# Decode attention of a hybrid decoder step: rotary keys of pages 4 to 7 in another row group, and another order of a pair's score products

## The chip, the cores and the metric

One core of a Trainium2 chip. The metric is the device time of one launch in microseconds (us). The kernel before needs 1447.38 us (median of 3 runs, 1442.13 to 1447.43).

## The reference, cut to what matters

The program is one inference step of a 2-layer decoder for 512 prompt tokens and for 8 sample sequences of 8 new tokens each, which have 1024 cached positions in 8 pages of 128. Each layer has three token mixers (a linear recurrence, latent attention with 8 heads, gated linear attention) and a mixture of 32 experts. The change lies in the latent attention of the samples, whose scores are a sum of two products, one over the 128 latent channels and one over the 32 rotary channels:

```python
s = (jnp.einsum('bqhr,bkr->bhqk', qa, ckv) + jnp.einsum('bqhr,bkr->bhqk', qp, kpe)).astype(F32) * scale
s = jnp.where(k_pos[None, :] <= qpos[:, None], s, -jnp.inf)
p = jax.nn.softmax(s, axis=-1).astype(ckv.dtype)
return jnp.einsum('bhqk,bkr->bqhr', p, ckv)
```

For a sample there are 8 x 8 = 64 rows (head and new token) and 1024 + 8 keys (the 8 new ones are taken out of all 64 new tokens with a mask).

## The kernel before

Everything is float32. TensorE (PE) multiplies a stationary operand, at most 128 rows by 128 columns, with up to 512 moving columns, and writes one of eight PSUM banks; a float32 product shows in the trace as two LDWEIGHTS and two MATMUL records, called two passes below. A stationary operand of 64 columns fills half of the columns of the array, one of 32 rows a quarter of its rows.

Per layer, after the input products, one written-out loop over ATT_STEPS = 36 steps (L1895 to L1955) sets the order of PE's work. In each step stand a score product of the prompt (L1902, L1903), transposes of probabilities (L1908), the offset sums of the gated linear attention (L1787, L1793), and in steps 14, 19, 24 and 29 `sample_scores(p)` (L1806 to L1825) for the p-th pair of samples; three steps later `sample_values(p)` (L1827 to L1849), three more later `sample_turn(p)`. VectorE (DVE), ScalarE (ACT) and GpSimd (POOL) have loops over the same steps in the same order. Each engine runs its own queue in order.

Every use of a PSUM bank is a key in one list (`psum_plan`, L154), and banks go round in the order of the list. `begin` (L362) waits until the last user of the bank has read it, `done` marks it full, `take` waits for full, `give` marks it read.

`sample_scores(p)` fills three banks: k = 0 with pages 0 to 3 (512 keys), k = 1 with pages 4 to 7, k = 2 with the 64 new tokens. The two samples of the pair, b2 = 0 and 1, lie in PSUM partitions 0 to 63 and 64 to 127, so their products use different halves of PE's columns. For each bank in turn come two products over the 128 latent channels (L1814), then two over the 32 rotary channels (L1818); bank 2 has two mask products besides (L1823). The rotary queries `qp` and the new rotary keys `kpeT` are there four times, once in every group of 32 partitions. The cached rotary keys `kpg` lie once, in the 32 partitions of their pair (L557), for all eight pages.

After that DVE's `sample_max(p)` (L1379) takes the maximum of each bank (L1382, three instructions), combines them (L1384), and goes on in the next step with the maximum of a prompt score (L1410). ACT takes the exponentials in the next step (L1019 for the prompt, L972 for the sample), and its copies (L982) feed `sample_values`. SyncE issues the loads of the pages (L545 to L559), two pairs ahead.

Of the kernel before, what the change touches and what calls it, by code (L numbers as in the profile page):

```python
# [23 lines left out]
DEPTH, D, SEQ, NB, NQ = 2, 1024, 512, 8, 8  # L24
NS = NB * NQ
T = SEQ + NS
# [3 lines left out]
PAGE, NPAGE = 128, 8  # L30
HEADS, NOPE, ROPE, VH = 8, 64, 32, 64
# [46 lines left out]
M_CAUSAL, M_SAMPLE, M_ID, M_TRI, M_ONE = 0, 128, 384, 512, 640  # L78
# [130 lines left out]
def hybrid_step(nc, a, o):  # L209
# [5 lines left out]
    with ExitStack() as ctx:  # L215
        def sb(name, shape, dt=F32):
            return ctx.enter_context(nc.sbuf_tensor(name, shape, dt))
# [6 lines left out]
        mask = sb("mask", [P, M_END], BF16)  # L224
# [25 lines left out]
        idb = mask[:, M_ID:M_ID + P]  # L250
        trib, oneb = mask[:, M_TRI:M_TRI + P], mask[:, M_ONE:M_ONE + P]

        def cut(region, at, *dims):
            n = int(np.prod(dims))
            v = region[:, at:at + n]
            if len(dims) == 1:
                return v
            names = "abcd"[:len(dims)]
            return v.rearrange(f"p ({' '.join(names)}) -> p {' '.join(names)}",
                               **{k: d for k, d in zip(names, dims)})  # L260
# [21 lines left out]
        kpeT = cut(re, 3776, T)  # L282
# [8 lines left out]
        qas = cut(re, 2304, NB, 64)  # L291
# [3 lines left out]
        qp = cut(re, 13056, NB, 64)  # L295
# [23 lines left out]
        outC = gtmp  # L319
        pg = [cut(rg, 4096, 2, NPAGE, 2 * P), cut(rb, 0, 2, NPAGE, 2 * P)]  # L320
        kpg = cut(rg, 8192, 2, NPAGE, P)
        CKV, CKVT = slice(0, P), slice(P, 2 * P)
        sprob, sprob_new = cut(rg, 10240, 1024), cut(re, 2944, NS)
        spT, spT_new = cut(rg, 11264, 8, P), cut(re, 3008, P)
# [37 lines left out]
        def begin(pe, L, key):  # L362

            b, n = place[key]
            if L * uses[b] + n > 0:
                pe.wait_ge(read[b], L * uses[b] + n)
            return bank[b]

        def done(ins, key):
            ins.then_inc(full[place[key][0]], 1)  # L370
# [114 lines left out]
        def _(sp):  # L485
# [30 lines left out]
            for L in range(DEPTH):  # L516
# [28 lines left out]
                for p in range(4):  # L545
                    page = [sp.value_load(pages[0:1, col:col + 1], min_val=0, max_val=a["cache"].shape[1] - 1)
                            for col in range(2 * p * NPAGE, 2 * (p + 1) * NPAGE)]
                    if p == 0:
                        take(sp, L, ("inter", 2))
                        sp.wait_ge(S["gla_out"], 32 * (L + 1))  # L550
                    if p > 1:
                        take(sp, L, ("sv", p - 2))
                    for n in range(2 * NPAGE):
                        sp.dma_start(pg[p % 2][:, n // NPAGE, n % NPAGE, :],
                                     a["cache"][L, bass.ds(page[n], 1)].rearrange("a p n -> (a p) n")) \
                            .then_inc(page_in[p % 2], 16)
                        sp.dma_start(kpg[ROPE * p:ROPE * (p + 1), n // NPAGE, n % NPAGE, :],  # L557
                                     a["cache_kpe"][L, bass.ds(page[n], 1)].rearrange("a p n -> (a p) n")) \
                            .then_inc(kpage_in[p % 2], 16)  # L559
                sp.wait_ge(S["out_c"], L + 1)  # L560
# [61 lines left out]
                for n in range(2 * TT):  # L622
                    t, k = n // 2, n % 2
# [1020 lines left out]
        def _(pe):  # L1644
            mm, tr = nc.tensor.matmul, nc.tensor.transpose
# [13 lines left out]
            for L in range(DEPTH):  # L1659
# [19 lines left out]
                for m, h in z_steps():  # L1679
                    n = Z_ORDER.index(m)  # L1680
# [6 lines left out]
                    bk = begin(pe, L, ("z", m, h))  # L1687
                    for k in range(KT):
                        ins = mm(bk[:mrows, 0:HALF], win[:, n % 4, k, :mrows], hT[:, k, cols],  # L1689
                                 start=k == 0, stop=k == KT - 1)  # L1690
# [8 lines left out]
                    if m == Z_X + 1:  # L1699
                        pe.wait_ge(S["sq_ready"], 6 * (L + 1))  # L1700
                        for h, cols in enumerate(halves):
                            bk = begin(pe, L, ("qsum", h))
                            mm(bk[:, 0:HALF], ones, sq[:, 0, cols], start=True, stop=False)
                            done(mm(bk[:, 0:HALF], ones, sq[:, 1, cols], start=False, stop=True), ("qsum", h))
                        for h, cols in enumerate(halves):
                            bk = begin(pe, L, ("kvsum", h))
                            done(mm(bk[:, 0:HALF], ones, sq[:, 2, cols], start=True, stop=True), ("kvsum", h))
                        for h, cols in enumerate(halves):
                            after(pe, L, ("z", Z_PE, h))
                            bk = begin(pe, L, ("kr", h))  # L1710
# [3 lines left out]
                    if m == Z_Y + 1:  # L1714
# [5 lines left out]
                        for hd in range(HEADS):  # L1720
                            for h, cols in enumerate(halves):
                                bk = begin(pe, L, ("q", hd, h))
                                for k in range(2):
                                    ins = mm(bk[:, 0:HALF], wq[:, k, hd * P:(hd + 1) * P], cq[:, k, cols],  # L1724
                                             start=k == 0, stop=k == 1)
# [4 lines left out]
                        for h, cols in enumerate(halves):  # L1730
                            bk = begin(pe, L, ("alpha", h))
                            done(mm(bk[:, 0:HALF], wa2[64:80, :], gaT[64:80, cols], start=True, stop=True), ("alpha", h))
                        pe.wait_ge(S["uk_in"], 32 * (L + 1))
                        for p in range(4):
                            bk = begin(pe, L, ("kn", p))
                            done(mm(bk[:, :], uk[:, p * P:(p + 1) * P], ckvT[:, 0:SEQ], start=True, stop=True), ("kn", p))

                    if m == Z_GV + 1:
                        for n in range(3):
                            bk = begin(pe, L, ("vtok", n))  # L1740
                            for i in range(2 if n < 2 else 1):
                                t = 2 * n + i
                                r = rows_of(t)
                                for j in range(2):
                                    after(pe, L, ("z", Z_GV + j, 1))
                                    ins = tr(bk[:r, i * 256 + j * P:i * 256 + (j + 1) * P], gv[:, j, t * P:t * P + r],
                                             ident)
                            done(ins, ("vtok", n))
                pe.wait_ge(S["kd_ready"], L + 1)
                bk = begin(pe, L, ("ktok", 0))  # L1750
                for t in range(4):
                    ins = tr(bk[:, t * P:(t + 1) * P], kd[:, t * P:(t + 1) * P], ident)
                done(ins, ("ktok", 0))
                bk = begin(pe, L, ("ktok", 1))
# [51 lines left out]
                def sample_scores(p):  # L1806
                    pe.wait_ge(page_in[p % 2], 16 * 2 * NPAGE * (2 * L + p // 2 + 1))
                    pe.wait_ge(kpage_in[p % 2], 16 * 2 * NPAGE * (2 * L + p // 2 + 1))
                    rows = slice(ROPE * p, ROPE * (p + 1))
                    for k in range(3):  # L1810
                        bk = begin(pe, L, ("ss", p, k))
                        n = 512 if k < 2 else NS
                        for b2 in range(2):
                            mm(bk[64 * b2:64 * b2 + 64, 0:n], qas[:, 2 * p + b2, :],  # L1814
                               pg[p % 2][:, b2, 4 * k:4 * k + 4, CKVT] if k < 2 else ckvT[:, SEQ:T],
                               start=True, stop=False)
                        for b2 in range(2):
                            ins = mm(bk[64 * b2:64 * b2 + 64, 0:n], qp[rows, 2 * p + b2, :],  # L1818
                                     kpg[rows, b2, 4 * k:4 * k + 4, :] if k < 2 else kpeT[rows, SEQ:T],
                                     start=False, stop=k < 2)  # L1820
                        if k == 2:
                            for b2 in range(2):
                                ins = mm(bk[64 * b2:64 * b2 + 64, 0:n], idb[:, 64 * b2:64 * b2 + 64],  # L1823
                                         mask[:, M_SAMPLE + p * NS:M_SAMPLE + (p + 1) * NS], start=False, stop=True)
                        done(ins, ("ss", p, k))  # L1825

                def sample_values(p):  # L1827
                    for k in range(3):
# [66 lines left out]
                for s in range(ATT_STEPS):  # L1895
                    for key in attention_order(s):
                        kind, hd = key[0], key[1]
                        bk = begin(pe, L, key)
                        if kind == "s":
                            i = key[2]  # L1900
                            n = (i + 1) * P
                            mm(bk[:, 0:n], qt[:, hd, i * P:n], kt[:, hd, 0:n], start=True, stop=False)  # L1902
                            ins = mm(bk[:, i * P:n], idb, mask[:, M_CAUSAL:M_CAUSAL + P], start=False, stop=True)  # L1903
                        elif kind == "pt":
                            i = key[2]
                            after(pe, L, ("s", hd, i))
                            for j in range(i + 1):
                                ins = tr(bk[:, j * P:(j + 1) * P], prob[:, (4 * hd + i) % 2, j * P:(j + 1) * P], ident)  # L1908
                        elif kind == "rs":
                            pe.wait_ge(S["rs_ready"], 4 * L + hd + 1)  # L1910
                            for i in range(4):
                                for n in range(2):
                                    c = 8 * (hd % 2) + 4 * n + i
                                    ins = mm(bk[VH * n:VH * (n + 1), i * P:(i + 1) * P],
                                             rsums[:, c:c + 1].to_broadcast([P, VH]), ident, start=True, stop=True)
                        else:
# [4 lines left out]
                            for i in range(4):  # L1921
                                for j in range(i + 1):
                                    for n in (2 * hd, 2 * hd + 1):
                                        ins = mm(bk[VH * (n % 2):VH * (n % 2 + 1), i * P:(i + 1) * P],  # L1924
                                                 vt[:, j, n * VH:(n + 1) * VH], pT[n % 3][:, i * (i + 1) // 2 + j, :],
                                                 start=j == 0, stop=j == i)
# [32 lines left out]
                bk = begin(pe, L, ("uvs",))  # L1959
                for hd in range(HEADS):  # L1960
                    ins = mm(bk[64 * (hd % 2):64 * (hd % 2) + 64, NS * (hd // 2):NS * (hd // 2 + 1)],
                             uv[:, hd * VH:(hd + 1) * VH], qas[:, :, NQ * hd:NQ * (hd + 1)], start=True, stop=True)
# [32 lines left out]
                bk = begin(pe, L, ("wos",))  # L1995
                for i, k in enumerate(MERGE_ORDER):
                    for n in range(2):
                        ins = mm(bk[NS * n:NS * (n + 1), :], merged[k][:, SEQ:T], wout[n][:, k, :],
                                 start=i == 0, stop=i == 7)
                done(ins, ("wos",))  # L2000
                pe.wait_ge(S["router_in"], 32 * (L + 1))
                for n, t in enumerate(ROWS_ORDER[:4]):
                    bk = begin(pe, L, ("wo", 1, n))
# [18 lines left out]
                for part in range(2):  # L2022
                    after(pe, L, ("lt", part))
                    for t in range(3 * part, min(3 * part + 3, TT)):
                        r = rows_of(t)
                        ins = mm(logits[:r, 36 * t:36 * t + 36], lgT[:, t * P:t * P + r],
                                 cst[:, C_PAIR:C_PAIR + 36], start=True, stop=True)
# [3 lines left out]
                bk = begin(pe, L, ("rank",))  # L2031
# [4 lines left out]
                for t in range(1, 4):  # L2036
                    mm(bk[:, EXPERTS * (t + 1):192], oneb, r_any[:, t:t + 1, :].to_broadcast([P, TT - t, EXPERTS]),
                       start=False, stop=False)
                ins = mm(bk[:, 160:192], oneb[:NS, :], r_any[:NS, 4, :], start=False, stop=True)
                done(ins, ("rank",))  # L2040

                bk = begin(pe, L, ("table",))
                for n in range(2 * TT):
                    r = rows_of(n // 2)
                    if n % TT == 0:
                        pe.wait_ge(S["place_ready"], 2 * L + n // TT + 1)
                    ins = mm(bk[:, 0:2 * TABLE], r_lo1[:r, n, :], r_hi1[:r, n].rearrange("p h c -> p (h c)"),
                             start=n == 0, stop=n == 2 * TT - 1)
# [149 lines left out]
```

## Time and profile before

| what | value |
|---|---|
| median of 3 runs | 1447.38 us (1442.13 to 1447.43) |
| the profiled execution, its own time | 1451.98 us |
| its span, first to last instruction | 1450.1 us |
| mean granted TensorE clock of the span | 0.926 of 2.4 GHz |
| busy share of the span: PE, DVE, ACT, POOL | 84%, 39%, 25%, 23% |

The profile is one execution, and times in it are microseconds from its first instruction. A view of the chain of waits lists pieces of the chain that ended last, in order of time: start, length, engine, line. A timeline lists instructions with the idle time of the engine before them in brackets and what ended it. A view by windows gives busy time of each engine in a stretch, then the granted clock (PEclk, 1.00 is 2.4 GHz and 0.50 is 1.2 GHz), the busy share of the DMA engines and GB/s. Ends of matmuls are modelled, so distances between starts are read.

### The profile page before, as it was taken

Reading aid. Unit: us, or ns where it says so; the run is one execution under the profiler, and the core shown is the slowest. Engines: PE = TensorE matmul, PEld = TensorE weight load, DVE = VectorE, ACT = ScalarE, POOL = GpSimd, SP = SyncE. Lnnn points to the kernel's source line nnn. Section 1 sums busy time; section 2 is a strip of 40 time slices with the busy share of each in tenths; the row PEclk is TensorE's granted clock in tenths of the full one; section 3 lists DMA queues with packets and bytes.
Section 4 is the critical chain, followed back from the end, with each engine's and each line's share of the span. In section 5 each row is a group of like instructions: output and inputs, shape, how many; then the busy total and the mean of one; then the engine's idle time right before and its main releaser. Section 6 shows DMA issues by size and latency. Waiting matters only on the chain.

```text
span 1450.1 us, 22273 instructions
## 1 busy us (share of the span) xinstructions
PE 1218.4 (84%) x7123; PEld 725.5 (50%) x7124; DVE 560.6 (39%) x1352; ACT 360.9 (25%) x825; POOL 335.8 (23%) x761
## 2 busy tenths in 40 slices
PE   7999987878956999999499998778799389999990
PEld 5777654455433444444277775454444244444440
DVE  3175666332252222222616736843213422222226
ACT  4233232354111111111314323324512011111112
POOL 0020520000003444444102034100000244444442
PEclk9999998789987999999699999986999699999995
DMA  6310033311577999997622002223207899999935
GB/s 241 110 40 30 1 94 88 91 59 73 191 281 308 392 404 414 419 417 290 245 80 69 30 1 71 70 79 103 82 21 275 331 402 416 418 411 365 355 123 199
DMA packets 105831, 293.24 MB, mean 202 GB/s; under 512 B 15934, under 2 KB 36638, under 8 KB 105378
## 3 DMA queue, kind: packets, MB, share of 16 engines
q1 hardware_dynamic: 91714, 267.31, 48.5%
q0 software_dynamic: 14048, 25.05, 4.6%
q8 instruction: 39, 0.64, 0.2%
q14 instruction: 30, 0.25, 0.1%
HBM read 285.89 MB, written 27.35 MB: 216 GB/s over the span
## 4 chain that ended last, share of the span: by engine, by line
PE 45%; issue 23%; POOL 13%; DVE 9%; ACT 5%; DMA 2%; POOLq 1%; SPq 0%; DVEq 0%; ACTq 0%
PE bank L1689 15%; PE bank L1971 7%; POOL sm L748 3%; POOL y_rows L760 3%; POOL ra L754 3%; PE bank L1902 3%; POOL rf L754 3%; PE bank L1724 2%; PE bank L1814 2%; PE bank L1924 2%; PE bank L1818 2%; PE bank L1885 1%; PE bank L1845 1%; DVE rg L1358 1%; DVE x L1632 1%
## 5 line engine op out<-in xcount | busy, mean ns | idle before, releaser
L1689 PE MATMUL bank<-ra,rb 128*128 128x288 f32 (+1 forms) x896 | 224.3, 413 | 1.9 <-ACT ra L810 1.9
L1689 PEld LDWEIGHTS bank<-ra,rb 128*128 128x128 f32 (+1 forms) x896 | 169.9, 191 | 53.7 <-issue 3.6
L1086 ACT ACTIVATE rb<-bank 128x128 f32<-128x128 f32 x72 | 20.0, 278 | 426.7 <-PE bank L2076 423.4
L1608 DVE TENSOR_TENSOR rb<-rb,bank 128x128 f32<-128x128 f32 x72 | 20.7, 287 | 247.8 <-ACT rb L1086 247.8
L748 POOL TENSOR_TENSOR sm<-cst 1x1 f32<-1x1 f32 x304 | 57.8, 191 | 232.7 <-DVE wlru L1602 190.3
L2076 PE MATMUL bank<-rg,rb 128*64 128x256 f32 x768 | 92.5, 395 | 7.9 <-issue 5.6
L2076 PE MATMUL bank<-re,rb 128*64 128x256 f32 x736 | 84.3, 382 | 3.2 <-issue 1.8
L2087 PE MATMUL bank<-re,rb 128*64 128x512 f32 x296 | 71.7, 605 | 14.2 <-DVE rb L1610 14.2
L2076 PEld LDWEIGHTS bank<-rg,rb 128*64 128x64 f32 x768 | 56.6, 142 | 52.8 <-issue 29.1
L2076 PEld LDWEIGHTS bank<-re,rb 128*64 128x64 f32 x736 | 52.6, 137 | 44.2 <-issue 22.4
L1902 PE MATMUL bank<-re 128*128 128x128 f32 (+3 forms) x128 | 58.7, 546 | 12.0 <-ACT rg L972 6.8
L742 POOL DMA_DIRECT2D h_rows<-re x6 | 3.4, 558 | 266.4 <-DVE re L1104 266.4
L2058 PE MATMUL bank<-cst,wlru 128*128 128x128 f32 x292 | 48.8, 291 | 17.4 <-DVE wlru L1621 17.4
L1787 PE MATMUL bank<-re,cst 128*128 128x512 f32 (+15 forms) x128 | 44.1, 468 | 17.5 <-DVE rf L1395 6.8
L1078 ACT COPY rb<-bank 128x512 f32<-128x512 f32 x74 | 43.4, 586 | 58.8 <-PE bank L2058 58.8
L1410 DVE TENSOR_REDUCE sm<-bank 128x1 f32<-128x128 f32 (+1 forms) x64 | 30.9, 489 | 62.7 <-PE bank L1903 61.9
L2087 PE MATMUL bank<-rg,rb 128*64 128x512 f32 x192 | 46.5, 605 | 9.2 <-DVE rb L1610 9.2
L2058 PEld LDWEIGHTS bank<-cst,wlru 128*128 128x128 f32 x292 | 31.1, 142 | 45.2 <-issue 27.3
L728 POOL TENSOR_TENSOR re<-rg 128x480 f32<-128x480 f32 (+14 forms) x30 | 20.1, 670 | 140.6 <-DVE re L1347 140.5
L2076 PE MATMUL bank<-rf,rb 128*64 128x256 f32 x448 | 51.2, 381 | 1.5 <-issue 0.8
L1616 DVE COPY rb<-bank 128x512 f32<-128x512 f32 x36 | 24.9, 692 | 60.4 <-PE bank L2087 60.4
L1616 DVE COPY rf<-bank 128x512 f32<-128x512 f32 x36 | 24.8, 690 | 59.7 <-PE bank L2087 59.7
(396 smaller groups left out, 2098.8 us busy)
## 6 DMA issues: line engine op xcount, KB each, us to landing
rg<-in_w_moe SPq DMA_DIRECT2D x24, 2048.0 KB, 15.8
re<-in_w_moe SPq DMA_DIRECT2D x20, 2048.0 KB, 16.0
re<-in_w_moe SPq DMA_DIRECT2D x30, 1024.0 KB, 18.9
rg<-in_w_moe SPq DMA_DIRECT2D x24, 1024.0 KB, 17.8
ra<-in_w_moe SPq DMA_DIRECT2D x10, 2048.0 KB, 17.0
rf<-in_w_moe SPq DMA_DIRECT2D x10, 2048.0 KB, 16.8
rb<-in_win SPq DMA_DIRECT2D x28, 512.0 KB, 3.4
rb<-in_w_moe SPq DMA_DIRECT2D x10, 1024.0 KB, 17.0
```

Of the source, the lines that this page charges most:

```text
L748: nc.gpsimd.tensor_tensor(sm[0:1, cell:cell + 1], cst[0:1, 0:1], cst[0:1, 0:1], ALU.mult)
L754: nc.gpsimd.indirect_dma_start(xg[k], None, h_halves, bass.IndirectOffsetOnAxis(ap=slot_now[k][:, 0:1], axis=0), bounds_check=2 * T - 1, o ...
L760: nc.gpsimd.indirect_dma_start(y_halves, bass.IndirectOffsetOnAxis(ap=home_now[k][:, 0:1], axis=0), ysb[k], None, bounds_check=4 * T - 1, ...
L1078: copy(xT, bank[0][:, :].rearrange("p (k h n) -> p k h n", k=4, h=2)).then_inc(S["xt_ready"], 1)
L1616: V.tensor_copy(ysb[k], bank[5][:, :]).then_inc(S["y_ready"], 1)
L1689: ins = mm(bk[:mrows, 0:HALF], win[:, n % 4, k, :mrows], hT[:, k, cols], start=k == 0, stop=k == KT - 1)
L1787: done(mm(bk[:, 0:n], cst[:, C_BM + j * P:C_BM + (j + 1) * P], gw[:, d % 2, 0:n], start=True, stop=True), ("dp", d, j))
L1902: mm(bk[:, 0:n], qt[:, hd, i * P:n], kt[:, hd, 0:n], start=True, stop=False)
L1971: ins = mm(bk[:r, :], merged[k][:, t * P:t * P + r], wout[n][:, k, :], start=i == 0, stop=i == 7)
L2058: ins = tr(bank[0][:, k * P:(k + 1) * P], rows_now[:, k * P:(k + 1) * P], ident)
L2076: ins = mm(bank[2][SLOTS * h:SLOTS * (h + 1), 0:DE], xT[:, k % 4, k // 4, :], wgu[s][:, k, h * DE:(h + 1) * DE], start=k == 0, stop=k == K ...
L2087: ins = mm(bank[5][SLOTS * n:SLOTS * (n + 1), :], actT[:, k, :], wdn[s][:, k, 512 * n:512 * n + 512], start=k == 0, stop=k == 1)
```

## The change

The rotary keys of pages 4 to 7 are loaded into another group of 32 partitions than those of pages 0 to 3: pair p has group p for the first four pages and group (p + 2) mod 4 for the last four. Number and size of the loads are the same. In `sample_scores` the three banks are begun together; then come the latent products of all three banks, then the rotary ones of banks 0 and 1 alternating between the banks and so between the row groups, then the rotary and mask products of bank 2. Each bank is marked full by its last product, as before.

```diff
+        rope_rows = lambda p, k: slice(ROPE * ((p + 2 * k) % 4), ROPE * ((p + 2 * k) % 4) + ROPE)
...
-                        sp.dma_start(kpg[ROPE * p:ROPE * (p + 1), n // NPAGE, n % NPAGE, :],
+                        sp.dma_start(kpg[rope_rows(p, n % NPAGE // 4), n // NPAGE, n % NPAGE, :],
...
-                    rows = slice(ROPE * p, ROPE * (p + 1))
+                    banks = [begin(pe, L, ("ss", p, k)) for k in range(3)]
                     for k in range(3):
-                        bk = begin(pe, L, ("ss", p, k))
-                        n = 512 if k < 2 else NS
                         for b2 in range(2):
-                            mm(bk[64 * b2:64 * b2 + 64, 0:n], qas[:, 2 * p + b2, :],
+                            mm(banks[k][64 * b2:64 * b2 + 64, 0:512 if k < 2 else NS], qas[:, 2 * p + b2, :],
                                pg[p % 2][:, b2, 4 * k:4 * k + 4, CKVT] if k < 2 else ckvT[:, SEQ:T],
                                start=True, stop=False)
-                        for b2 in range(2):
-                            ins = mm(bk[64 * b2:64 * b2 + 64, 0:n], qp[rows, 2 * p + b2, :],
-                                     kpg[rows, b2, 4 * k:4 * k + 4, :] if k < 2 else kpeT[rows, SEQ:T],
-                                     start=False, stop=k < 2)
-                        if k == 2:
-                            for b2 in range(2):
-                                ins = mm(bk[64 * b2:64 * b2 + 64, 0:n], idb[:, 64 * b2:64 * b2 + 64],
-                                         mask[:, M_SAMPLE + p * NS:M_SAMPLE + (p + 1) * NS], start=False, stop=True)
-                        done(ins, ("ss", p, k))
+                    for b2 in range(2):
+                        for k in range(2):
+                            rows = rope_rows(p, k)
+                            ins = mm(banks[k][64 * b2:64 * b2 + 64, 0:512], qp[rows, 2 * p + b2, :],
+                                     kpg[rows, b2, 4 * k:4 * k + 4, :], start=False, stop=True)
+                            if b2 == 1:
+                                done(ins, ("ss", p, k))
+                    rows = rope_rows(p, 0)
+                    for b2 in range(2):
+                        mm(banks[2][64 * b2:64 * b2 + 64, 0:NS], qp[rows, 2 * p + b2, :], kpeT[rows, SEQ:T],
+                           start=False, stop=False)
+                    for b2 in range(2):
+                        ins = mm(banks[2][64 * b2:64 * b2 + 64, 0:NS], idb[:, 64 * b2:64 * b2 + 64],
+                                 mask[:, M_SAMPLE + p * NS:M_SAMPLE + (p + 1) * NS], start=False, stop=True)
+                    done(ins, ("ss", p, 2))
```

## Rows read from the trace of the kernel before

**Rows 1.** The page: the chain that ended last, by engine and by line.

```profile
PE 45%; issue 23%; POOL 13%; DVE 9%; ACT 5%; DMA 2%; POOLq 1%; SPq 0%; DVEq 0%; ACTq 0%
PE bank L1689 15%; PE bank L1971 7%; POOL sm L748 3%; POOL y_rows L760 3%; POOL ra L754 3%; PE bank L1902 3%; POOL rf L754 3%; PE bank L1724 2%; PE bank L1814 2%; PE bank L1924 2%; PE bank L1818 2%; PE bank L1885 1%; PE bank L1845 1%; DVE rg L1358 1%; DVE x L1632 1%
```

**Rows 2.** Chain of waits, 220 to 229 us: pair 0 of layer 0.

```profile
220.34 0.14 issue
220.47 1.08 PE bank L1814 x4
221.55 1.00 PE bank L1818 x4
222.55 1.01 PE bank L1814 x4
...
224.83 0.26 PE bank L1818 x4
...
225.24 1.27 PE bank L1787 x4
```

**Rows 3.** The same chain: pairs 1, 2, 3 of layer 0, pair 2 of layer 1.

```profile
253.37 1.91 PE bank L1814 x4
255.27 1.16 PE bank L1818 x4
...
259.12 0.74 PE bank L1787 x4
...
275.94 1.89 PE bank L1814 x4
...
283.53 0.41 PE bank L1814 x4
...
284.55 0.99 PE bank L1787 x4
...
311.05 1.01 PE bank L1814 x4
...
315.76 0.84 PE bank L1902 x2
...
979.17 1.98 PE bank L1814 x4
...
987.87 0.99 PE bank L1787 x4
```

**Rows 4.** Timeline of PE, 372.6 to 380 us: passes of L1998, first and last.

```profile
372.67 0.64 PE L1998 MATMUL bank<-rg,rf 128*64 128x512 f32 x1
...
379.16 0.59 PE L1998 MATMUL bank<-ra,re 128*64 128x512 f32 x1
```

**Rows 5.** Timeline of PE: passes of L1866 in flight at 164.67 and at 164.98 us.

```profile
164.40 0.50 PE L1866 MATMUL bank<-re 64*128 64x64 f32 x3
...
164.74 0.50 PE L1866 MATMUL bank<-re 64*128 64x64 f32 x5
```

**Rows 6.** Timeline of DVE behind the products of pair 0 and of pair 3.

```profile
224.92 1.42 DVE L1382 TENSOR_REDUCE sm<-bank 128x1 f32<-128x512 f32 x3
226.37 0.15 DVE L1384 TENSOR_REDUCE sm<-sm 128x1 f32<-128x3 f32 x1
227.92 0.69 DVE L1410 TENSOR_REDUCE sm<-bank 128x1 f32<-128x512 f32 x1 [1.39 <-PE bank L1903]
...
313.12 0.69 DVE L1382 TENSOR_REDUCE sm<-bank 128x1 f32<-128x512 f32 x1 [2.04 <-PE bank L1818]
...
316.69 0.56 DVE L1410 TENSOR_REDUCE sm<-bank 128x1 f32<-128x384 f32 x1 [0.48 <-PE bank L1903]
```

**Rows 7.** Windows of all engines, 500 to 600 us, in the experts of layer 0.

```profile
500.00:600.00 100.00, 90.50 (x626) 46.12 (x624) 23.10 (x56) 12.09 (x28) 42.50 (x112) 1.00 1.02 408
```

**Rows 8.** Windows of all engines, before and in the slow-clock stretch of pair 2.

```profile
265.80:276.00 10.20, 7.00 (x70) 5.19 (x69) 4.61 (x18) 3.22 (x10) 0.00 (x0) 1.00 0.19 55
276.00:293.10 17.10, 15.33 (x58) 6.82 (x60) 4.34 (x17) 5.79 (x15) 0.00 (x0) 0.50 0.38 107
```

## The prediction

> **What bounds the kernel now.** I read the page first: its chain that ended last is PE for 45% of the span, and the two lines that the change reorders, L1814 and L1818, stand in it with about 2% each [rows 1]. Then I read the chain of waits around each block of score products. In pair 0 the whole block is a link of it, from 220.47 until L1787 begins at 225.24, 4.77 us, with no gap inside [rows 2]. The same holds for pair 1 (253.37 to 259.12, 5.75 us), pair 2 (275.94 to 284.55, 8.61 us) and pair 3 (311.05 to 315.76, 4.71 us), and layer 1 repeats it: its pair 2 takes 979.17 to 987.87, 8.70 us [rows 3]. So some 24 us a layer, 48 in all, are PE time that sets the end, and a block that ends sooner is worth its gain at once, unless another engine then ends last.
>
> Where the time goes inside: an entry "x4" is two products of two passes each. Two latent products of 512 columns take 1.01 us, two rotary ones 1.00 us [rows 2]: 32 rows cost as much as 128. The price of a pass comes from L1998, which has the same shape as L1814 (128 rows, 64 columns, 512 moving) in two column halves: 16 pairs of passes start between 372.67 and 379.16 [rows 4], 15 steps of 0.43 us. I call this a slot: in it one pass runs in each column half. A group of two products is then two slots, 0.86 us, and 0.14 us that is paid when the number of rows changes (the array empties and weights load in the open); in L1998, where nothing changes, that cost is absent. The group of 64 columns takes 0.26 us [rows 2], which is 0.14 and two slots of 0.06.
>
> **The change, part by part.**
>
> *Order by row count.* Before, a block has seven groups: 128 rows, 32, 128, 32, 128, 32, mask. After, it has three: 128, 32, mask. Four changes go, 4 x 0.14 = 0.56 us at the full clock. In pair 2 the clock is 0.50 [rows 8]: a group takes 1.89, which is two slots of 0.86 and 0.17, the small one 0.41 [rows 3]; four changes are 0.7 us.
>
> *Rotary products in two row groups.* Before, banks 0 and 1 take two slots each, four together. After, the four products stand in four different quarters of 32 rows by 64 columns. If all four run side by side, two slots remain: 0.86 us less, 1.72 at the half clock. No row shows this with 512 columns; the nearest is L1866, which puts four products on rows 0 to 63 and then four on rows 64 to 127, into two banks. While only the first row group runs, three passes are in flight; 0.31 us later, with the first group not yet done, five are [rows 5]. So row groups do overlap here, and column halves do in [rows 2, 4]. Bounds: 0.86 less (both at once), and 1.72 more (eight passes one after another, since two neighbours no longer share a row group). I take the first end, to which L1866 is nearer.
>
> By the Trainium skill, "TensorE: Matmul & The Clock Gate", Part 3, four row tiles of 512 columns gave 3.07 times one, not 4; with that loss, a factor of 1.30, on the two slots of two row groups, the sum below would be some 2.6 us smaller, an estimate from that page; no row here shows it.
>
> *Block totals.* Full clock: 0.56 + 0.86 = 1.42 us less in pairs 0 and 3. Half clock, pair 2: 0.7 + 1.72 = 2.4. Pair 1 starts slow: its first group takes 1.91 and its second 1.16 [rows 3], so the clock rose 0.34 us into the second, at 255.61. With the rise there, the new block has two slow slots behind its weight load (until 255.18), half a slow one and half a fast one (255.83), the fourth (256.26), then 0.12 + 0.14 + 0.86 + 0.12 + 0.14 + 0.15, end 257.79 instead of 259.12: 1.33 less.
>
> *What is late next.* The maxima of DVE. From the first L1382 to the end of L1384 it needs 1.6 us (224.92 to 226.52) [rows 6]. Bank 0 is now complete only with the last rotary slots, bank 1 at the same time. In pair 0 DVE starts these at 224.92 anyway, held by its own work, and would still end at 226.52; L1410 began at 227.92 after 1.39 us of waiting for PE [rows 6], so 1.37 of the 1.42 come through. In pair 3 DVE began at 313.12, 0.05 after its bank [rows 3, 6]. Now bank 0 is complete 0.08 (first group) + 1.98 (four slots, two small ones, one change) + 1.00 after 311.05, at 314.1; DVE ends at 315.7, and L1410 moves from 316.69 to 315.75: 0.95 instead of 1.42. In pair 1 the same sum leaves between 1.05 (by DVE) and 1.33 (by PE): I take 1.2. In pair 2 DVE has time: 2.4.
>
> *Waits moved.* The block begins with three bank waits instead of one. The two added ones are for older users of the list, one to several steps back; I cost them as passed at once. Where PE stands idle ahead of the block (pairs 0 and 2), the two more instructions are open; one such start took 0.14 us of issue [rows 2], so between 0 and 0.28, and I take 0.1, since two conditions can share an instruction. In pairs 1 and 3 they lie under products still running. Queued behind them on PE is only the block itself.
>
> *Page loads.* Same number, bytes and order on SyncE's queue; only the destination partitions differ. No page load is a link of the chain in these blocks [rows 2, 3], and pairs 2 and 3 are loaded two pairs ahead; nothing, and if that cover went, the wait would stand ahead of the first L1814.
>
> *Behind it.* All that follows starts from the end of this stage, the expert loads too: they fill the DMA engines later (1.02 busy, 408 GB/s [rows 7]), so an earlier start is an earlier end.
>
> Sum per layer: 1.37 + 1.2 + 2.4 + 0.95 - 0.2 = 5.7 us; two layers 11.4. The profiled execution took 1451.98, so it would be 1440.6. The median shown is 4.6 lower, 1447.38; the same step down from there gives 1436.0 us.
>
> **The rivals.**
>
> *The clock of pair 2 rises.* It fell at 276.0, when the block began after PE had stood idle (7.00 busy of 10.20 us), and stayed at 0.50 through the block and 8.5 us more [rows 8]. In pair 1 it rose 2.2 us into the block [rows 3]. Would the denser block, which also starts 2.6 us sooner, bring it back as soon, the rest of the block (6.2 - 2.2 us) would halve, 2 us, and of the 6.7 us of PE work behind it up to 3.3 more. That is 4 to 10 us in two layers: 1426 to 1432. For it: in pair 1 the clock did rise inside the block. Against: in both layers pair 2's block ran slow to its end, and the waits behind the block do not shrink. Chance 0.10. In the other direction the same shift moves other slow stretches; I leave 4 us either way in the range, about half of the spread that the kernel before shows between 1442.13 and 1451.98.
>
> *Row groups take turns, pairs stay.* The rotary part keeps four slots; then the change does not do what its order asks. Four changes are left as gain: 0.56 + 0.5 + 0.7, and 0.1 in pair 3, where DVE starts 0.86 later; less 0.2 of waits, 1.7 a layer, 1444.0. Against it stands L1866 [rows 5]. Chance 0.09.
>
> *Passes start strictly in program order.* Then neighbours share a slot only as second pass with first pass: five slots for the rotary part, 0.43 more than before against 0.56 saved, at the half clock 0.86 against 0.7; with DVE in pair 3 and the waits +0.4 a layer, 1448.2. The Trainium skill, same page and part, says so: MATMULs are "strict FIFO, no reordering" in start and end. By that rule each rotary group of before would need three slots and 1.43 us. The trace disagrees: it took 1.00 [rows 2], and the second row group of L1866 was in flight before the first had ended [rows 5]. Chance 0.03.
>
> *Slower: alternating breaks the sharing.* Neighbours now differ in row group, and only products of one row group share a slot. Then eight slots stand where four were: +1.72 - 0.56 = 1.16 in pairs 0 and 3, +1.2 in pair 1, +3.44 - 0.7 = 2.7 in pair 2, with waits 6.4 a layer: 1460.2. It decides from 5.3 slots up (four and 0.56 / 0.43); below that the block is still shorter than before. Against it again L1866. Chance 0.05.
>
> **How the numbers follow.** The forecast case has 0.73. Clock (4 us either way) and the waits (1 us) make it 1431 to 1441. The range goes to 1426 for the rising clock and to 1444 for the row groups that take turns, and leaves out strict order, the slower case and tails. The bound of faster and slower, 0.5%, is 7.2 us, about what a measurement of this kernel can tell from no change: below 1440.1 lie nine tenths of the forecast case and the rising clock, 0.74; within it the rest of the forecast case, turns and strict order, 0.21; slower 0.05.
>
> **What would show it.** In the chain, pair 0's block as one run of L1814 (some 2.0 us), one of L1818 (1.1) and the mask, 3.35 us in all; pair 2's about 6.2. In PE's timeline four L1818 passes start within some 0.03 us, and the next four 0.43 later. DVE's L1382 of banks 0 and 1 without a wait between them, and L1410 of pair 3 without one for PE. It is wrong if L1818 of banks 0 and 1 takes over 1.7 us at full clock (no overlap), if a bank wait appears ahead of L1814, or if the blocks shrink and the time does not.

## The result, and the profile after

The changed kernel takes 1425.8 us (median of 10 runs, 1418.37 to 1427.15), the kernel before in the same group of runs 1445.49 us (10 runs, 1433.46 to 1452.45): ratio 0.9853, 95% interval 0.9823 to 0.9882. That is 19.7 us where 11.4 were forecast, and 0.2 us under the low end of the range. The profiled execution of the changed kernel took 1420.74 us, its span is 1418.9, its mean granted clock 0.941 (before 0.926). Both profiles are from the edges of their kernels' runs, one from the slow edge and one from the fast one, so the 31 us between them overstate the change.

The page of the changed kernel, its chain that ended last, by engine and by line:

```profile
PE 45%; issue 24%; POOL 13%; DVE 9%; ACT 5%; DMA 2%; POOLq 2%; DVEq 0%; SPq 0%; ACTq 0%
PE bank L1690 16%; PE bank L1976 7%; POOL sm L749 3%; POOL y_rows L761 3%; POOL ra L755 3%; POOL rf L755 3%; PE bank L1907 2%; PE bank L1725 2%; PE bank L1929 1%; PE bank L1890 1%; PE bank L1788 1%; DVE x L1633 1%; PE bank L1850 1%; PE bank L1656 1%; PE bank L1813 1%
```

Lines have moved: L1813 are the latent products, L1819 the rotary ones of banks 0 and 1, L1825 and L1828 the rotary and mask products of bank 2. The latent ones have gone from 2% to 1%, the rotary ones are below the list [rows 1]. The chain of waits of the changed kernel, pair 0 of layer 0, then pairs 1, 2 and 3 (start, length, engine, line):

```profile
220.29 0.35 issue
220.64 2.05 PE bank L1813 x12
222.69 1.02 PE bank L1819 x8
223.71 0.11 PE bank L1825 x4
223.81 0.15 PE bank L1828 x2
223.97 1.27 PE bank L1788 x4
...
251.23 2.46 PE bank L1813 x12
253.68 1.02 PE bank L1819 x8
...
254.96 0.74 PE bank L1788 x4
...
270.33 2.05 PE bank L1813 x12
272.38 1.02 PE bank L1819 x8
...
273.66 0.56 PE bank L1788 x4
...
295.80 1.98 PE bank L1813 x12
297.79 1.04 PE bank L1819 x7
298.83 0.02 issue
298.85 1.43 DVE sm L1383 x3
300.28 0.02 issue
300.31 0.16 DVE sm L1385
300.46 0.47 DVE sm L1411
```

Pair 0's block is 3.33 us (220.64 to 223.97) instead of 4.77 [rows 2]; it was to be 3.35. Eight rotary passes now take 1.02 us, about what four took (1.00). Pair 1's block is 3.73 us (251.23 to 254.96), 2.0 less where 1.33 was forecast for PE: it too spends less of its time at the half clock. Pair 2's block is 3.33 us, not the 6.2 forecast: its clock is up. Behind pair 3 three maxima of DVE stand in the chain, without a wait between them, as forecast.

The starts of the blocks tell where layer 0 gained. Before, they were 220.47, 253.37, 275.94 and 311.05 [rows 2, 3], now 220.64, 251.23, 270.33 and 295.80. From 0 to 1 the gain is 2.3 us, from 1 to 2 another 3.5, from 2 to 3 9.6. Of these 9.6, 5.3 are the block of pair 2 (8.61 less 3.33); the other 4.4 lie in the work behind it. Windows of the changed kernel at pair 2 of both layers, busy time of PE, PE weight loads, DVE, ACT, POOL, then the granted clock, DMA share and GB/s:

```profile
270.00:287.10 17.10, 13.87 (x123) 9.56 (x120) 5.64 (x20) 11.85 (x27) 0.00 (x0) 1.00 0.42 117
...
956.00:973.00 17.00, 14.19 (x123) 9.88 (x123) 5.77 (x22) 11.37 (x25) 0.00 (x0) 1.00 0.40 114
```

Before, the same work began with 17.1 us at 0.50 [rows 8], which hold 58 passes of PE; now there are 123 in as long a stretch.

### The profile page after: what moved, and what is told of

It reads as the page before. It is cut to its first block, busy times and chain, and to the rows that moved or that the text cites. A ratio compares the mean times of both kernels' runs of the same rounds, so it can differ in the third digit from the quotient of the medians.

```text
span 1418.9 us, 22281 instructions
## 1 busy us (share of the span) xinstructions
PE 1186.4 (84%) x7123; PEld 716.2 (50%) x7124; DVE 558.8 (39%) x1352; ACT 360.4 (25%) x825; POOL 333.9 (24%) x761
## 3 DMA queue, kind: packets, MB, share of 16 engines
HBM read 285.89 MB, written 27.35 MB: 221 GB/s over the span
## 4 chain that ended last, share of the span: by engine, by line
PE 45%; issue 24%; POOL 13%; DVE 9%; ACT 5%; DMA 2%; POOLq 2%; DVEq 0%; SPq 0%; ACTq 0%
PE bank L1690 16%; PE bank L1976 7%; POOL sm L749 3%; POOL y_rows L761 3%; POOL ra L755 3%; POOL rf L755 3%; PE bank L1907 2%; PE bank L1725 2%; PE bank L1929 1%; PE bank L1890 1%; PE bank L1788 1%; DVE x L1633 1%; PE bank L1850 1%; PE bank L1656 1%; PE bank L1813 1%
## 5 line engine op out<-in xcount | busy, mean ns | idle before, releaser
L1907 PE MATMUL bank<-re 128*128 128x128 f32 (+3 forms) x128 | 53.7, 504 | 12.0 <-ACT rg L973 7.0
L1411 DVE TENSOR_REDUCE sm<-bank 128x1 f32<-128x128 f32 (+1 forms) x64 | 30.9, 487 | 49.3 <-PE bank L1908 48.6
```

## The experiments

The kernel before was run in each group of kernels again: 1447.58 (17 runs), 1445.88 (15) and 1447.42 us (11).

**Order alone.** All rotary keys of a pair in one row group, rotary products bank by bank:

```diff
-        rope_rows = lambda p, k: slice(ROPE * ((p + 2 * k) % 4), ROPE * ((p + 2 * k) % 4) + ROPE)
+        rope_rows = lambda p, k: slice(ROPE * p, ROPE * p + ROPE)
...
-                    for b2 in range(2):
-                        for k in range(2):
-                            rows = rope_rows(p, k)
+                    for k in range(2):
+                        rows = rope_rows(p, k)
+                        for b2 in range(2):
```

> Only the order of the changed kernel: 128-row products of all three banks, then the rotary ones bank by bank, all keys of a pair in one row group as before. Theory of slots (0.43 us for a pass in each column half, 0.14 us for each change of the number of rows): four changes fewer and no slot fewer, so pair 0's block takes 4.2 us (before 4.77, changed kernel 3.33), and the sum gives 3.5 us less than before. If the remaining 8 us of the gain of the changed kernel hang on the clock of pair 2's stretch, then this kernel shows whether 0.56 us a block is enough to bring the clock back: about 1442 if the stretch stays at 0.50, some 1432 if it goes to 1.00. Rival: the gain is all in the order and the row groups do nothing: block 3.3 us, time as the changed kernel's 1426.

Measured: 1432.84 us, ratio 0.9903 (0.9870 to 0.9936). The chain of waits of this kernel, pair 0:

```profile
218.61 2.05 PE bank L1813 x12
220.66 1.86 PE bank L1819 x8
222.53 0.11 PE bank L1824 x4
222.64 0.15 PE bank L1827 x2
222.79 1.27 PE bank L1788 x4
```

The block is 4.18 us as the slots say: four fewer changes, four rotary slots (1.86). But the time is 14.7 us lower, not 3.5, and pair 2's block is 4.18 us in both layers (270.00 to 274.18, 964.80 to 968.98): the clock is up with this order too.

**Two row groups, bank by bank.** The changed kernel with the second edit above alone.

> The changed kernel with the rotary products issued bank by bank (both column halves of bank 0 in its row group, then both of bank 1 in the other) instead of alternating. Theory that each quarter of the array takes up its passes on its own as they are issued: the four still run side by side, pair 0's block takes 3.3 us and the time is the changed kernel's, 1426 within 4. Rival, passes start strictly in program order: the alternation matters, five slots instead of two, block 4.6 us.

Measured: 1424.78 us, ratio 0.9842 (0.9805 to 0.9878). The chain, pair 0:

```profile
218.23 2.05 PE bank L1813 x12
220.28 1.02 PE bank L1819 x8
```

The same 1.02 us, the same time: the alternation in the change does nothing, the two row groups next to each other do what it was thought to do. PE's timeline at 220.61 and at 220.91 us:

```profile
220.21 0.66 PE L1819 MATMUL bank<-rg,re 32*64 32x512 f32 x4
...
220.69 0.61 PE L1819 MATMUL bank<-rg,re 32*64 32x512 f32 x4
```

The pass that marks bank 0 full is the fourth of these eight in the program; by the semaphore that it counts up in the trace it is one of the second four here, behind the first passes of bank 1. So passes of different quarters of the array do not start in the order of the program, and "each engine runs its own queue in order" is too strong for them.

**Alternating in one row group.** The changed kernel with the first edit alone.

> The changed kernel with all rotary keys of a pair in one row group again, so that the rotary products alternate between banks but not between row groups. Theory of slots: the passes of a column half follow each other and the other half runs beside it, four slots, block 4.2 us, time as with the order alone. Rival: alternating between banks alone lets products overlap (block 3.3 us), or it parts the column halves (eight slots, block 5.9 us, some 1455).

Measured: 1429.79 us, ratio 0.9883 (0.9855 to 0.9914). The chain, pair 0:

```profile
218.41 2.05 PE bank L1813 x12
220.46 1.87 PE bank L1819 x8
```

Four slots again, as with the order alone; the rival that alternating between banks parts the column halves is refuted, since 1.87 us are not eight slots. (The slower rival of the prediction had fallen with the 1.02 us of the changed kernel.) The time is 3 us under that of the order alone, at a higher clock: 0.942 against 0.937 in the middle of the runs.

**Row groups alone, old order.**

```diff
-                    rows = slice(ROPE * p, ROPE * (p + 1))
                     for k in range(3):
+                        rows = rope_rows(p, k % 2)
...
-                        sp.dma_start(kpg[ROPE * p:ROPE * (p + 1), n // NPAGE, n % NPAGE, :],
+                        sp.dma_start(kpg[rope_rows(p, n % NPAGE // 4), n // NPAGE, n % NPAGE, :],
```

> The kernel before with only the row groups of the changed one: the keys of pages 4 to 7 in another row group, the products in the order of before. Theory of slots: between the rotary products of bank 0 and of bank 1 stand 128-row products, so nothing can overlap; block 4.77 us and time as before, 1445 within 4. Rival: the other row group alone spares the change of weights, or the loads to other partitions matter: off by more than 0.3%.

Measured: 1444.03 us, ratio 0.9989 (0.9955 to 1.0023). No difference shows, so the loads to other partitions cost and save nothing that can be seen. In pair 0 four rotary passes take 1.00 us here as before: with products of 128 rows between them, the two row groups share nothing. Windows of this kernel at pair 2 of both layers, columns as above:

```profile
270.70:287.80 17.10, 15.34 (x66) 7.34 (x64) 4.01 (x15) 6.08 (x18) 0.00 (x0) 0.50 0.42 113
967.00:984.10 17.10, 15.34 (x60) 6.83 (x60) 3.98 (x14) 5.72 (x16) 0.00 (x0) 0.50 0.37 107
```

The slow stretch of the kernel before stands here as there, and again it begins with the block (270.26 and 966.85). So with these four the theory was: the old order of pair 2 brings the slow stretch. The next four tested it.

**Latent products twice.** Order alone, but a block longer than before:

```diff
-                    for k in range(3):
+                    for n, k in enumerate((0, 1, 0, 1, 2)):
...
-                               start=True, stop=False)
+                               start=True, stop=n < 2)
```

> The kernel with the order alone, but the latent products of banks 0 and 1 are computed twice (the second time over the first): four slots more, so its block is longer than before, 5.8 us against 4.77 at the full clock. Theory that the slow-clock stretch at pair 2 came with the rotary groups standing between the latent ones: pair 2 of both layers still runs at 1.00 (5.8 us, where before it took 8.6), and the time is some 12 to 14 us over the order alone, near 1445. Rival, that only the shorter block or its earlier end kept the clock up: pair 2 runs at 0.50 again, its block takes 11 us, and the time is 1460 or more.

Measured: 1447.13 us, ratio 1.0004 (0.9978 to 1.0031). At the full clock the block is 5.8 us (pair 3, 310.99 to 316.81). Pair 2 of both layers began slow, and rose. Windows at these blocks, layer 0 and then layer 1:

```profile
278.60:282.00 3.40, 3.40 (x10) 1.22 (x8) 0.23 (x1) 0.38 (x3) 0.00 (x0) 0.50 0.52 133
282.00:285.80 3.80, 3.80 (x27) 1.63 (x23) 0.91 (x2) 0.00 (x0) 0.00 (x0) 1.00 0.54 151
985.20:988.60 3.40, 3.40 (x12) 1.18 (x10) 0.00 (x0) 0.25 (x2) 0.00 (x0) 0.50 0.52 137
```

The longer block, in the new order, left the slow stretch after 3.4 us, so a shorter block is not what ends it. As the block is longer, the time is that of the kernel before, at a better clock (middle of the runs 0.937).

**Old order, shorter block.** The kernel before without the rotary products of bank 1, so pages 4 to 7 have no rotary part in the scores:

```diff
...
-                        for b2 in range(2):
+                        for b2 in range(2) if k != 1 else ():
                             ins = mm(bk[64 * b2:64 * b2 + 64, 0:n], qp[rows, 2 * p + b2, :],
```

> The kernel before, in its old order, without the rotary products of bank 1 (pages 4 to 7 get no rotary part): the block is 1.0 us shorter at the full clock, 3.7 us, which is less than with the order alone (4.1). Theory of the order: the rotary group of bank 0 still stands between latent ones, pair 2 stays at 0.50 (6.7 us) and the time is before less some 9 us, 1438. Rival, block length: pair 2 goes to 1.00 (3.7 us), and the time is at or below that of the order alone, 1430 or less.

Measured: 1420.98 us, ratio 0.9815 (0.9774 to 0.9856). The total is no measure here: with other scores the experts get other tokens, and 26.83 MB are written instead of 27.35. The blocks are. They take 3.55 us by PE's starts; pair 2 of layer 0 ran at the full clock, pair 2 of layer 1 did not (6.43 us):

```profile
961.80:978.90 17.10, 15.34 (x74) 8.82 (x76) 4.09 (x15) 6.58 (x18) 0.00 (x0) 0.50 0.36 110
```

One block each way: neither theory as it stood. It seemed that meeting a slow stretch depends on when the block begins; the one that began as the clock fell stayed slow in the old order, though it was shorter. (Pair 1 of the kernel before, which began 4.6 us into a slow stretch, did rise inside its block [rows 3].)

**New order for pair 2 alone.** Both versions of the function stand in the kernel, with the new row groups for all pairs:

```diff
+                def sample_scores(p):
+                    (scores_new if p == 2 else scores_old)(p)
```

> The changed kernel with the new order for pair 2 alone; pairs 0, 1 and 3 in the order of before (the row groups are the new ones for all). Theory that most of the surplus gain is the clock at pair 2: its block takes 3.3 us in both layers (before 8.6) and the work behind it runs at 1.00, together some 6 to 8 us a layer, time 1431 to 1435. Rival, that the clock at pair 2 rose because pairs 0 and 1 ended sooner: pair 2 stays at 0.50 (6.2 us), time 1440 to 1442.

Measured: 1436.42 us, ratio 0.9928 (0.9899 to 0.9957), just above the span expected. Windows of this kernel: pair 1 of layer 0 (old order), then pair 2 (new order) and what follows, then both in layer 1:

```profile
247.00:267.50 20.50, 18.30 (x57) 8.83 (x58) 7.30 (x23) 5.27 (x19) 0.66 (x2) 0.50 0.26 72
277.80:281.20 3.40, 3.38 (x8) 1.11 (x10) 0.53 (x3) 0.72 (x3) 0.00 (x0) 0.50 0.56 147
281.20:298.00 16.80, 13.57 (x114) 10.47 (x110) 4.77 (x16) 11.11 (x24) 0.00 (x0) 0.90 0.28 81
950.20:967.30 17.10, 15.55 (x54) 7.35 (x53) 6.75 (x21) 5.27 (x19) 0.65 (x2) 0.50 0.23 62
977.50:980.90 3.40, 3.25 (x8) 1.13 (x10) 0.38 (x3) 0.84 (x3) 0.00 (x0) 0.50 0.51 144
```

This is the plainest run of all. In both layers pair 2's new block started as the clock fell, as pair 2's did in the kernel before, and the slow stretch ended after 3.4 us instead of 17.1; the block took 5.0 and 4.9 us. And the long stretch was still there: now at pair 1, where the old order had begun slow.

**New order for all pairs but 2.** The same kernel with `p != 2`, run twice.

> The other half: the new order for pairs 0, 1 and 3, the old one for pair 2. By the theory of the clock at pair 2, that pair still runs at 0.50 (8.5 us) in both layers, and pairs 0, 1 and 3 bring 1.4 + 1.2 + 0.95 us a layer, 7 us in all: 1440. Rival, earlier start of pair 2: its block runs at 1.00 (4.7 us), time 1430 or less.

Measured: 1420.93 us, ratio 0.9840 (0.9791 to 0.9889), from 4 runs. Pair 2's block ran at the full clock in both layers, in the old order (265.40 to 270.16 in the chain, 4.76 us). The theory that the old order of pair 2 brings the slow stretch had fallen: pair 2 began sooner here and met none.

> The new order in pairs 0, 1 and 3 alone, once more, since its first time rested on few runs. If pair 2's new order is worth its slots even where the clock stays up, this kernel is some 3 us slower than the changed one: 1428. Rival: it is as fast as the changed one or faster (1421), then the new order of pair 2 is worth nothing once pair 2 starts at the full clock.

The second time: 1428.02 us, ratio 0.9870 (0.9843 to 0.9897), 6 runs. That is 2.2 us over the changed kernel's 1425.8 and 5.0 over its second median below, around the 3 us that pair 2's slots were to be worth; but the same kernel had taken 1420.93, and why the two differ by 7 us these runs do not show. Pair 2 again ran at the full clock. Pair 0 of layer 1, in the new order, began as the clock fell (909.54), and it rose after 3.4 us:

```profile
910.00:913.40 3.40, 3.40 (x16) 1.50 (x16) 3.30 (x11) 1.06 (x3) 0.67 (x1) 0.50 0.47 137
```

**The changed kernel again.**

> The changed kernel once more, as the control of this group on its chip: 1426 within 3. For the share of the clock: at the same mean granted clock it is 11 us under the kernel before (the sum of the forecast was 11.4), the rest of the gain is a clock that is higher by 0.01. Rival: at an equal clock the distance is the whole gain of 20 us, or nothing.

Measured: 1423.01 us, ratio 0.9846 (0.9814 to 0.9878). Each run comes with its mean granted clock, so equal clocks can be compared. Between 0.936 and 0.939 lie 4 of 43 runs of the kernel before (1436.47, 1437.73, 1437.86, 1433.50, mean 1436.4) and 10 of 18 runs of the changed one (mean 1426.2): 10.2 us. The middle clock of all these runs is 0.929 before and 0.939 after; runs of the kernel before lie at 1453 to 1458 for a clock of 0.921 and 0.922 and at 1433.5 for 0.939, about 1.2 us for each 0.001. So 0.010 of clock is some 12 us by this slope. Together that is 22 us, and the medians of these 43 and 18 runs are 22.9 us apart (1446.3 and 1423.4): by this estimate the two shares are about equal. Other kernels bear it out: five runs of the order alone at 0.937 have a mean of 1432.7, 3.7 us under the kernel before at such a clock, where its slots were to bring 3.5, and the row groups alone took 1436.31 to 1437.58 at 0.936 and 0.937, as the kernel before (1436.47 to 1437.86). But an equal mean clock does not fix the time: the kernel with the new order for all pairs but 2 took 1418.43, 1423.08 and 1427.81 us at 0.941.

**A third row group for bank 2.** To see whether more is to be had:

```diff
+                    for b2 in range(2):
+                        mm(banks[2][64 * b2:64 * b2 + 64, 0:NS], idb[:, 64 * b2:64 * b2 + 64],
+                           mask[:, M_SAMPLE + p * NS:M_SAMPLE + (p + 1) * NS], start=False, stop=False)
+                    rows = slice(ROPE * ((p + 1) % 4), ROPE * ((p + 1) % 4) + ROPE)
+                    for b2 in range(2):
+                        ins = mm(banks[2][64 * b2:64 * b2 + 64, 0:NS], qp[rows, 2 * p + b2, :], kpeT[rows, SEQ:T],
+                                 start=False, stop=True)
+                    done(ins, ("ss", p, 2))
                     for b2 in range(2):
                         for k in range(2):
                             rows = rope_rows(p, k)
...
-                    rows = rope_rows(p, 0)
-                    for b2 in range(2):
-                        mm(banks[2][64 * b2:64 * b2 + 64, 0:NS], qp[rows, 2 * p + b2, :], kpeT[rows, SEQ:T],
...
```

> The changed kernel, and bank 2 besides: its mask products directly behind the latent ones (same number of rows), its rotary products in a third row group, issued first. By the theory of slots one change of the number of rows goes (0.14) and two slots of 0.06 run beside others: block 3.0 us instead of 3.26, some 1.5 us in all at an equal clock, at the edge of what can be seen. Rival: a third row group shares nothing more (block 3.26), or the bf16 mask beside float32 products costs more than the change it spares.

Measured: 1427.22 us, ratio 0.9859 (0.9828 to 0.9889). The block is 3.04 us by PE's starts where it was 3.26, as the slots say, but behind pair 3 DVE takes it back, and no gain shows against the changed kernel:

```profile
300.65 1.98 PE bank L1813 x12
...
303.74 1.43 DVE sm L1383 x3
...
305.20 0.16 DVE sm L1385
305.35 0.47 DVE sm L1411
```

**And DVE takes bank 2 first.**

```diff
-                    for k, n in enumerate((512, 512, NS)):
+                    for k, n in ((2, NS), (0, 512), (1, 512)):
```

> The kernel with the third row group, and DVE takes the maximum of bank 2 first, which is complete before banks 0 and 1. If DVE sets the end behind pair 3, as read from the changed kernel, then the maximum of the prompt score there comes 0.2 us sooner after the block's start than in the kernel with the third row group alone; the total moves by less than 1 us. Rival: DVE does not bind, nothing moves.

Measured: 1424.75 us, ratio 0.9851 (0.9822 to 0.9879). The chain at pair 3:

```profile
295.38 1.98 PE bank L1813 x12
...
298.47 1.30 DVE sm L1383 x2
...
299.80 0.15 DVE sm L1385
299.95 0.48 DVE sm L1411
```

From the block's start to L1411 it is 4.57 us, with the third row group alone 4.70: DVE does bind there, and 0.13 us come off. The total cannot be told from the changed kernel's. No version here beats it by more than its measurement is uncertain.

## Why the prediction was right and wrong

*The order by row count, right.* Four changes of 0.14 us were to go; with the order alone the block is 4.18 us instead of 4.77 [rows 2], 0.59 less.

*The row groups, right.* Two slots instead of four: 1.02 us for eight passes, 1.86 without the second row group. PE's timeline of the changed kernel at 222.67 and at 223.29 us shows the four quarters starting together, the next four 0.48 later:

```profile
222.62 0.66 PE L1819 MATMUL bank<-rg,re 32*64 32x512 f32 x4
...
223.10 0.61 PE L1819 MATMUL bank<-rg,re 32*64 32x512 f32 x4
```

The Trainium skill, "TensorE: Matmul & The Clock Gate", Part 3, has a loss (3.07 times for four row tiles), and matmuls that start and end in strict order. Neither is seen here with two row groups: they took 1.02 us where one group's two slots had taken 1.00 [rows 2], and the order in the program changed nothing (1.02 both ways).

*The maxima of DVE, right.* L1411 of pair 3 now comes 4.66 us after the block's start (295.80 to 300.46), before 5.64 (311.05 to 316.69 [rows 3, 6]): 0.98 sooner, 0.95 were forecast. In pair 0 it is 6.00 us instead of 7.45 [rows 2, 6], 1.45 sooner, 1.37 forecast.

*Waits moved, a little more.* In pair 0 the time between DVE's release and the first product went from 0.14 [rows 2] to 0.35 us, 0.21 where 0.1 was taken; it lies within the bounds given.

*Page loads, right.* The row groups alone changed nothing (0.9989).

*The saved slots, right as far as equal clocks can tell.* At an equal mean clock 10.2 us are found, an estimate. The 11.4 us forecast had pair 2 at the slow clock; with pair 2 at the full clock the prediction's own terms give some 1.37 + 1.33 + 1.42 + 0.95 - 0.2 = 4.9 a layer, 9.8 us.

*The clock of pair 2, wrong.* The step that failed is the term 2.4 us for pair 2: the sum kept its block at the half clock in both layers, 8.6 us shortened to 6.2, with the work behind it as slow as before, and left the rise of the clock to a rival of chance 0.10, beside "4 us either way" for all other clock effects. The block took 3.33 us in both layers at the full clock, and from the start of pair 2 to that of pair 3 the two profiles differ by 9.6 us in layer 0 and 8.2 in layer 1 (979.17 to 1014.25 before, 956.72 to 983.60 now). The time that came out, 1425.8, lies at the low end of that rival, 1426. But it did not come about in the rival's way, by a clock that falls at the block and rises inside it: in the changed kernel the clock did not fall at pair 2 in either layer, so that the number fits is in part luck. In every profile with the new order in all pairs pair 2 ran at the full clock (save where the latent products were doubled).

The argument set against the rising clock was that pair 2's block ran slow to its end in both layers; that went with the old order, which the change removes. In the old order blocks that began about where the clock fell stayed slow for 17.1 us (pair 2 in both layers of the kernel before, and of the row groups alone, layer 1 of the shorter block, layer 1 of the kernel with the new order at pair 2 alone). Layer 1 of the kernel before, columns as above:

```profile
979.20:996.30 17.10, 15.34 (x58) 6.81 (x60) 4.06 (x15) 5.62 (x15) 0.00 (x0) 0.50 0.37 110
```

In the new order three that began so rose after 3.4 us, and so did four of the order with doubled latent products (pairs 0 and 2 of both layers). And blocks that end sooner move the later ones: in the changed kernel pair 2 began at the full clock in both layers, as did even an old pair 2 behind new pairs 0 and 1. Two stretches of 17.1 us at the half clock are 0.012 of the mean clock of a span of 1450 us, about the 0.010 by which the middle clocks of the two kernels differ (an estimate). What in the old order holds the clock down these runs do not show; neither the length of a block (shorter and still slow, longer and soon fast) nor the second row group (order alone is enough) is it. Nor do they show why the stretch went on for 8.5 us behind the block, or why pair 2 met none when it began sooner.

The other point is the execution taken as basis. The rows came from one at 1451.98 us with a clock of 0.926, while runs of the same kernel went down to 1433.5 us at 0.939. Whether those lacked the long stretches at pair 2 is not shown: no profile of one was taken, and the row groups alone had both stretches in an execution of 1439.09 us. The four executions known at the forecast lay 9.9 us apart (1442.13 to 1451.98), nearly the gain forecast; that was the sign that the clock may be worth as much as the edit.

## What to carry to other kernels

Put products with few contraction rows next to each other in different row groups and banks, and keep products of one shape together: the first saves whole passes, the second the changes between shapes, and the order inside such a group does not matter. Where a profile shows a critical block at the half clock, price the change at both clocks as two cases of like weight, and read the clock of several executions before taking one as the basis. Compare kernels at an equal mean clock to estimate what is saved work and what a better clock, and take several runs for it.

## What the runs showed of the hardware that was not expected

The same program differs by 24 us between runs (1433.5 to 1457.5 over 43 runs of the kernel before), and the mean granted clock (0.939 and 0.922 at these two) goes with it almost run by run. A slow stretch that began with a block lasted 17.1 us with rotary and latent products in turn and 3.4 us with the latent ones together. Passes for four quarters of the array that were issued quarter by quarter started side by side, at no loss (1.02 us for eight passes of 512 columns).
